# Rows first, normed in groups, modulated in place, with narrow products in quarters of the array

### What is the reference?

```python
mx = (silu(c) @ w_ada + b_ada)                  # 6 * 1024 columns
sh1, sc1, ga1, sh2, sc2, ga2 = split(mx, 6)
csh1, csc1, ... = split(silu(c_ctx) @ w_ada + b_ada, 6)
pc = (rmsnorm(ctx, g_norm1) * (1 + csc1) + csh1) @ w_in
px = (rmsnorm(x, g_norm1) * (1 + sc1) + sh1) @ w_in
g = p[..., OFF_G:OFF_BR] + b_gates              # 16 gate columns
```

### Which lines change?

Loads: the condition, the identity and all ten tiles of rows are queued first, then the parameters, the four quarters of `w_ada` (into four buffers, in the order 0, 2, 1, 3) and the gate columns, which the host now lays out contiguously; the bias rows `ga1b` and `ga2b` come after the weights of values, queries and keys. Rows are squared, scaled and turned in three groups (context, four tiles, four tiles) and evacuated unmodulated into `XT`. The modulation is then applied in place in `XT`, in two halves of the channels. The products with `w_ada` and with the gate columns put four of the eight channel blocks into four groups of 32 columns of the array (`tile_position`), and a product with `group_sum` adds the four partial sums; for the gates that product stands behind the first tile of value rows.

The diff is cut to its core; most removed lines stand in the functions above.

```diff
+    ROWS1 = [(t.cl, j, TT + j) for j in range(2)] + [(t.xl, j, j) for j in range(TT)]
+    GROUPS1 = ((0, 2), (2, 6), (6, 10))
+    ADA1 = (0, 2, 1, 3)
+    ada_w = [as_cols(w) for w in t.wslot + [t.ada_w3]]
+    by_dve = lambda k: k not in (2, 5)
...
+        sp.dma_start(t.cond[0:8, :], rows_of(A["c"])).then_inc(*landed("cond", 0))
+        sp.dma_start(t.cond[8:16, :], A["c_ctx"].rearrange("(r p) -> r p", p=P)).then_inc(*landed("cond", 1))
+        sp.dma_start(t.ident[:, :], C["ident"]).then_inc(*landed("ident"))
+        for j in range(2):
+            sp.dma_start(t.cl[:, j, :], tile_of(ctx_rows, j)).then_inc(*landed(f"rows{TT + j}", "norm1"))
+        for j in range(TT):
+            sp.dma_start(t.xl[:, j, :], tile_of(x_rows, j)).then_inc(*landed(f"rows{j}", "norm1"))
...
+        sp.dma_start(t.group_sum[:, :], C["group_sum"]).then_inc(*landed("constants", 13))
         sp.dma_start(t.bgates[:, :], A["b_gates"].rearrange("o k h -> (k h) o")).then_inc(*landed("bgates"))
+        for u, n in enumerate(ADA1):
+            sp.dma_start(ada_w[u], w_ada[:, :, halves(n)]).then_inc(*landed(f"ada_w{u}"))
+        sp.dma_start(t.wg[:, :, 0:16], A["w_gates"]).then_inc(*landed("w_gates"))
+        sp.wait_ge(*at("ada_filled", 0))
+        sp.dma_start(as_cols(t.wslot[0]), w_in[:, :, OFF_V:OFF_V + 512]).then_inc(*landed("wslot0", "v"))
+        for n in range(2):
+            sp.wait_ge(*at("ada_filled", 1 + n))
+            sp.dma_start(as_cols(t.wslot[1 + n]), w_in[:, :, OFF_QK + n * 512:OFF_QK + (n + 1) * 512]).then_inc(*landed(f"wslot{1 + n}", "qk"))
+        sp.wait_ge(*at("rows_turned", 2, KD - 1))
+        sp.dma_start(RS, C["reset"]).then_inc(*landed("reset"))
         sp.dma_start(t.ga1b[:, :], row_of(A["b_ada"][:, 2 * D:3 * D])).then_inc(*landed("b_ada_rows", 0))
         sp.dma_start(t.ga2b[:, :], row_of(A["b_ada"][:, 5 * D:6 * D])).then_inc(*landed("b_ada_rows", 1))
...
-        sp.wait_ge(*at("rows_turned", 23))
...
     def tensor_program(pe):
...
+        def turn_params(i):
+            src, n = ((t.silu_rows, 16), (t.params1, 64), (t.params2, 72), (t.params3, 76))[i]
             b, free = take(("params", i), ("columns", i))
             pe.wait_ge(*free)
             pe.transpose(psum[b][:, 0:n], src[:, :], t.ident[0:n, 0:n]).then_inc(*up("params_turned", i))
+        def turn_group(g):
+            r0, r1 = GROUPS1[g]
+            pe.wait_ge(*at("rows_scaled", r1 - 1))
+            for k in range(0, KD, 1 if g else 2):
+                b, free = take(("xt", g, k), ("xt_ve" if g and k % 2 else "xt_ac", g, k))
+                pe.wait_ge(*free)
+                for i in range(4):
+                    src, j, _ = ROWS1[r0 + (i if g else i % 2)]
+                    mm = pe.transpose(psum[b][:, blocks(i)], src[:, j, blocks(k if g else k + i // 2)], t.ident[:, :])
+                mm.then_inc(*up("rows_turned", g, k))
+        pe.wait_ge(*at("ident"))
+        pe.wait_ge(*at("cond_silu"))
+        turn_params(0)
+        turn_group(0)
+        turn_group(1)
+        pe.wait_ge(*at("constants"))
+        for i in range(1, 4):
+            turn_params(i)
+        turn_group(2)
         pe.wait_ge(*at("columns", 0))
...
+        for u in range(4):
+            b, free = take(("ada", u), ("ada_rows", u))
             pe.wait_ge(*free)
...
-                mm = pe.matmul(psum[b][0:2, :], t.silu_c[:, k:k + 9:8], w[:, k, :], start=k == 0, stop=k == KD - 1)
...
+            pe.wait_ge(*at(f"ada_w{u}"))
+            for n in range(2):
+                for g in range(4):
+                    k = 2 * g + n
+                    mm = pe.matmul(psum[b][32 * g:32 * g + 32, :], t.silu_pad[:, k, :], ada_w[u][:, k, :], start=n == 0, stop=n == 1, tile_position=(0, 32 * g))
+            mm.then_inc(*up("ada_filled", u))
+            if u % 2:
+                b, free = take(("ada_cols", u // 2), ("mod1", u // 2, "cols"))
                 pe.wait_ge(*free)
...
+                pe.wait_ge(*at("ada_rows", u))
+                for v in range(2):
+                    for j in range(4):
+                        o = 8 * v + 2 * j
+                        mm = pe.matmul(psum[b][:, o:o + 2], t.ada[:, u - 1 + v, blocks(j)], t.group_sum[:, 0:2], start=True, stop=True)
+                mm.then_inc(*up("ada_cols", u // 2))
         pe.wait_ge(*at("w_gates"))
...
+        pe.wait_ge(*at("wg_pad"))
+        pe.wait_ge(*at("xm_ctx", KD - 1))
+        pe.wait_ge(*at("xm_ac"))
+        pe.wait_ge(*at("xm_ve"))
+        for c, cols in SPANS:
+            b, free = take(("gate_parts", c), ("gate_parts", c))
             pe.wait_ge(*free)
...
-                mm = pe.matmul(psum[b][0:16, 0:n], t.wg[:, k, :], t.XT[:, k, c:c + n], start=k == 0, stop=k == KD - 1)
...
+            for n in range(2):
+                for g in range(4):
+                    k = 2 * g + n
+                    mm = pe.matmul(psum[b][32 * g:32 * g + 32, 0:cols], t.wg[:, k, :], t.XT[:, k, c:c + cols], start=n == 0, stop=n == 1, tile_position=(0, 32 * g))
+            mm.then_inc(*up("gate_parts_filled", c))
...
             value_rows(j)
+            if j == 0:
+                for c, cols in SPANS:
+                    b, free = take(("gates", c), ("gate_rows", c))
+                    pe.wait_ge(*free)
+                    pe.wait_ge(*at("gate_parts", c))
+                    pe.matmul(psum[b][0:16, 0:cols], t.group_sum[:, 0:16], gate_parts(c), start=True, stop=True).then_inc(*up("gates_filled", c))
...
+        def squares(g):
+            r0, r1 = GROUPS1[g]
+            for n in range(r0, r1):
+                src, j, row = ROWS1[n]
+                ac.wait_ge(*at(f"rows{row}", "norm1"))
+                if n:
+                    ac.wait_ge(*at("squares", n - 1))
+                ac.activation(t.junk[:, :], src[:, j, :], ACT.Square, accum_out=t.small[:, n:n + 1]).then_inc(*up("squares", n))
+            ac.wait_ge(*at("norm1_ms", g))
+            ac.activation(t.small[:, 32 + r0:32 + r1], t.small[:, 16 + r0:16 + r1], ACT.Sqrt).then_inc(*up("norm1_sd", g))
+        squares(0)
+        squares(1)
+        for k in range(0, KD, 2):
+            ac.wait_ge(*at("rows_turned", 0, k))
+            ac.copy(t.XT[:, k:k + 2, 0:NCTX], filled("xt", 0, k)[:, :].rearrange("p (k n) -> p k n", k=2)).then_inc(*up("xt_ac", 0, k))
+        squares(2)
+        for g in (1, 2):
+            c = SPANS[g][0]
+            for k in range(0, KD, 2):
+                ac.wait_ge(*at("rows_turned", g, k))
+                ac.copy(t.XT[:, k, c:c + 512], filled("xt", g, k)[:, :]).then_inc(*up("xt_ac", g, k))
+        ac.wait_ge(*at("xt_ac"))
+        ac.wait_ge(*at("xt_ve"))
+        for k in range(KD):
+            if k % 4 == 0:
+                ac.wait_ge(*at("mod1", k // 4))
+            if not by_dve(k):
+                o = t.XT[:, k, NCTX:TA]
+                ac.activation(o, o, ACT.Identity, scale=t.mod1[:, 0, k:k + 1], bias=t.mod1[:, 1, k:k + 1]).then_inc(*up("xm_ac", k))
+            o = t.XT[:, k, 0:NCTX]
+            ac.activation(o, o, ACT.Identity, scale=t.mod1[:, 2, k:k + 1], bias=t.mod1[:, 3, k:k + 1]).then_inc(*up("xm_ctx", k))
         for c, n in SPANS:
...
+            ac.wait_ge(*at("gate_parts_filled", c))
+            ac.copy(gate_parts(c), filled("gate_parts", c)[:, 0:n]).then_inc(*up("gate_parts", c))
...
             value_rows(j)
+            if j == 0:
+                ac.wait_ge(*at("bgates"))
+                for c, n in SPANS:
+                    ac.wait_ge(*at("gates_filled", c))
+                    ac.activation(G[:, c:c + n], filled("gates", c)[0:16, 0:n], ACT.Identity, bias=t.bgates[:, 0:1]).then_inc(*up("gate_rows", c))
...
+        def scale_rows(g):
+            r0, r1 = GROUPS1[g]
+            ve.wait_ge(*at("squares", r1 - 1))
+            ve.tensor_scalar(t.small[:, 16 + r0:16 + r1], t.small[:, r0:r1], 1.0 / D, EPS, ALU.mult, ALU.add).then_inc(*up("norm1_ms", g))
+            ve.wait_ge(*at("norm1_sd", g))
+            settle(ve.reciprocal(t.small[:, 48 + r0:48 + r1], t.small[:, 32 + r0:32 + r1]), "norm1_rs", g)
+            for n in range(r0, r1):
+                src, j, _ = ROWS1[n]
+                row = src[:, j, :]
+                ve.tensor_scalar(row, row, t.small[:, 48 + n:49 + n], None, ALU.mult).then_inc(*up("rows_scaled", n))
+        def evacuate_group(g):
+            c = SPANS[g][0]
+            for k in range(1, KD, 2):
+                ve.wait_ge(*at("rows_turned", g, k))
+                ve.tensor_copy(t.XT[:, k, c:c + 512], filled("xt", g, k)[:, :]).then_inc(*up("xt_ve", g, k))
+        ve.wait_ge(*at("params_turned", 0))
+        ve.wait_ge(*at("silu_pad_zero"))
+        cond_cols = filled("params", 0)[:, 0:16]
+        ve.tensor_copy(t.silu_pad[:, :, 0:2], cond_cols.rearrange("p (v k) -> p k v", v=2))
+        ve.tensor_copy(t.silu_c[:, :], cond_cols).then_inc(*up("columns", 0))
+        scale_rows(0)
+        scale_rows(1)
+        evacuate_group(1)
+        scale_rows(2)
```

(140 more changed lines are left out.)

### What did one profiled run look like?

How to read it: one execution, slowest core, us unless ns; L and a number is a source line. 1 busy time by engine, 2 the same in 40 slices (tenths; PEclk the granted TensorE clock), 3 DMA queues, 4 the chain that set the end, 5 groups by cost and what they waited for, 6 DMA issues and landing times.

```text
span 2141.9 us, 21409 instructions
## 1 busy us (share of the span) xinstructions
PE 1962.6 (92%) x8674; PEld 1470.8 (69%) x8674; DVE 1243.3 (58%) x1432; ACT 840.9 (39%) x1092; POOL 210.5 (10%) x113
## 2 busy tenths in 40 slices
PE   6999978788999999895699999999986999999998
PEld 1444548776566666773488888888865888876786
DVE  1249868941111111547688989898974275894335
ACT  3221135321010110253487878888764322324310
POOL 0100015100000000001211211111210000300003
PEclk9999999889899999996799999999996999999999
DMA  7312030621110112235699999999975111111221
GB/s 278 124 43 79 0 101 1 209 89 59 40 40 20 59 40 75 84 150 202 225 366 389 391 401 378 404 390 400 387 261 180 40 40 40 40 40 40 102 95 79
DMA packets 104212, 341.68 MB, mean 160 GB/s; under 512 B 9201, under 2 KB 42965, under 8 KB 79538
## 3 DMA queue, kind: packets, MB, share of 16 engines
q1 hardware_dynamic: 93266, 313.48, 38.4%
q0 software_dynamic: 4608, 16.78, 3.1%
q10 hardware_dynamic: 6240, 10.05, 1.3%
HBM read 314.84 MB, written 25.21 MB: 159 GB/s over the span
## 4 chain that ended last, share of the span: by engine, by line
PE 69%; DVE 10%; ACT 3%; DMA 2%; issue 2%; ACTq 0%; DVEq 0%
PE bank L916 7%; PE bank L918 7%; PE bank L917 7%; PE bank L796 5%; PE bank L959 4%; PE bank L960 4%; PE bank L961 4%; PE bank L693 3%; PE bank L694 3%; PE bank L695 3%; DVE expert_w_lo L1860 2%; PE bank L1100 2%; PE bank L1102 2%; PE bank L1101 2%; PE bank L838 1%
## 5 line engine op out<-in xcount | busy, mean ns | idle before, releaser
L1860 DVE TENSOR_TENSOR expert_w_lo<-wslot,expert_w_hi 128x2048 fp32r<-128x2048 f32 x188 | 422.1, 2283 | 18.5 <-ACT expert_w_hi L1354 18.2
L1354 ACT CAST expert_w_hi<-wslot 128x2048 fp32r<-128x2048 f32 x192 | 358.5, 1913 | 42.9 <-DMA wslot<-in_experts 42.5
L916 PE MATMUL bank<-expert_w_hi,expert_xT_hi 128*128 128x512 f32 x512 | 202.0, 394 | 5.4 <-DVE expert_xT_lo L1864 5.4
L918 PE MATMUL bank<-expert_w_hi,expert_xT_lo 128*128 128x512 f32 x512 | 200.4, 392 | 0.0
L917 PE MATMUL bank<-expert_w_lo,expert_xT_hi 128*128 128x512 f32 x512 | 200.2, 391 | 0.0
L959 PE MATMUL bank<-XFT_hi,block_w_hi 128*128 128x512 f32 x416 | 170.9, 411 | 5.1 <-DVE block_w_lo L1901 3.7
L960 PE MATMUL bank<-XFT_lo,block_w_hi 128*128 128x512 f32 x416 | 166.2, 400 | 0.0
L961 PE MATMUL bank<-XFT_hi,block_w_lo 128*128 128x512 f32 x416 | 166.1, 399 | 0.0
L693 PE MATMUL bank<-XT_hi,slot_part 128*128 128x512 f32 x320 | 132.9, 415 | 1.5 <-DVE FT L1769 1.5
L694 PE MATMUL bank<-XT_lo,slot_part 128*128 128x512 f32 x320 | 126.5, 395 | 0.0
L695 PE MATMUL bank<-XT_hi,slot_part 128*128 128x512 f32 x320 | 126.5, 395 | 0.0
(11 more groups left out here) (413 smaller groups left out, 3684.1 us busy)
## 6 DMA issues: line engine op xcount, KB each, us to landing
wslot<-in_experts SPq DMA_DIRECT2D x192, 1024.0 KB, 10.2
wslot<-in_w_in SPq DMA_DIRECT2D x26, 1024.0 KB, 5.2
wslot<-in_w_ada SPq DMA_DIRECT2D x4, 2048.0 KB, 14.1
FT<-in_w_ada SPq DMA_DIRECT2D x8, 1024.0 KB, 6.6
wslot<-in_w_in SPq DMA_DIRECT2D x3, 2048.0 KB, 13.5
x_rows<-in_x SPq DMA_DIRECT2D x8, 512.0 KB, 12.6
H<-in_w_ada SPq DMA_DIRECT2D x4, 1024.0 KB, 5.4
wslot<-ld_rows SPq DMA_DIRECT2D x2, 2048.0 KB, 9.2
```

What stands on the lines that cost most here:

```text
L916: pe.matmul(bank[:, :], x_hi[:, kk, :], t.e_hi[r][:, k, :], start=kk == 0, stop=False)
L918: mm = pe.matmul(bank[:, :], x_lo[:, kk, :], t.e_hi[r][:, k, :], start=False, stop=kk == KD - 1)
L1354: ac.copy(t.e_hi[r][:, :, :], e_raw[r]).then_inc(*up("e_hi", n))
L1860: ve.tensor_tensor(t.e_lo[r][:, :, :], e_raw[r], t.e_hi[r][:, :, :].bitcast(F32), ALU.subtract).then_inc(*up("e_lo", n))
```

### How long did it take before?

| what | before |
|---|---|
| median of 3 runs | 2143.95 us (2143.63 to 2146.61) |
| profiled execution, its own time | 2143.2 us |
| its span in the trace | 2141.9 us |
| PE busy | 1962.6 us (92%) |
| DVE busy | 1243.3 us (58%) |
| ACT busy | 840.9 us (39%) |
| PE busy, 40 to 60 us | 13.00 of 20 us, granted clock 0.74 |
| DMA, 20 to 40 us | 396 GB/s |
| DMA, 100 to 120 us | 0 GB/s |

### What did the forecast say?

The prediction took the serial start to be bound by loads, then a chain, with TensorE nearly continuous afterwards. Value rows at 58.5 instead of 88.11 us save 29.5 us, less 2 is 27.5 us: 2116.5 us, range 2109 to 2126 us.

### What happened to the run time?

Faster: a run takes 1.0% less time than it did.

The changed kernel takes 2122.78 us (median of four runs, 2119.78 to 2124.93) against 2143.79 us before in the same series: a ratio of 0.9899, 95% interval 0.9882 to 0.9917, so 21 us faster.

The account below looks back on a forecast made before the run.

Parts of the forecast that it names:

- What is saved ahead of the value rows moves the end: Serial start before value rows at 88.11 us: TensorE is nearly continuous after, so the end moves by as much.
- the sum of parts behind the first value tile: Behind the first value tile: adding up the gate parts gives back about 2 us.
- the wait for them stayed: Ahead of the packed rows: the wait of 3.26 us should stay, its chain also waiting on evacuated value rows.
- The last weights land near 40 us and set the last modulation product, done near 43.6 us: End of loads: last quarter of modulation weights lands near 40 us, then its product takes 3.6 us.
- The terms given for the landing: Loads: start about 4 us sooner and drop 1 MB of bias rows, some 3 us at 396 GB/s.
- Copying, turning and adding the columns takes 4 us: After the last modulation product: copying, turning and adding up the columns takes 4 us.
- The last scalings in place take 3 us: Ahead of the gates: last in-place scalings take 3 us, at 0.68 us for a row tile of the same size.
- The gates take 7.5 us instead of 19.05 us: Gate product: two and a half quartered products, 5 us at full clock, 9 us at half, about 7.5 us mixed.
- The terms as said: Path to the gates: last weights near 40 us, then 3.6, 4 and 3 us; gates start near 51 us.
- A clock that stays at half speed behind the quartered products: Value products: clock stays at 0.50, their 55.20 us double, about 2172 us; called the strongest way to the other side.
- A gate chain that paces the packed rows: Packed rows: if the gate chain paces them, 6 us are lost and the kernel ends near 2122 us.

### Why was the prediction right, and where its terms were off?

The direction and the range held: 2116.5 us was said, within 2109 to 2126 us, and 2122.78 us came. The main cause of the measured 21 us is that the products with `w_ada` and with the gate columns run in four column groups at once: in the new order that is worth 23.5 us, 15.4 us by the modulation and 8.1 us by the gates. The new order of loads, norm and turning gains nothing by itself, and is what lets the shorter products count; with them it is worth 16.9 us:

| | whole products | quartered products |
|---|---|---|
| order of before | 2143.79 to 2144.12 us | 2139.68 us |
| new order | 2146.32 us | 2122.78 us |

Alone, the new order changed the time by less than the runs resolve (ratio 0.9996 to 1.0019), and the quarters gained 4.4 us; together they gained 21 us. TensorE works in order: once rows load first, the turned rows stand ahead of the modulation products, which started at 34 to 35 us instead of 17.16 us. Whole, they ended at 63.2 us; in quarters, at 46.6 us. In the old order the last rows landed just before 44.83 us and the first were turned only at 55.49 us, so shorter modulation products merely waited for loads, 8.74 us ahead of the last quarter. TensorE's timeline of the kernel before:

```profile
55.49 0.66 PE L598 MATMUL bank<-ident,ctx_rows 128*128 128x128 f32 x2 [6.14 <-issue]
```

Point by point:

- *What is saved ahead of the value rows moves the end.* Right. Value rows started 24.96 us sooner, less 2.25 us for the sum of parts behind the first value tile (2 us was said); the packed rows came 22.45 us sooner, and the wait for them stayed (3.32 us after 3.26 us).
- *The last weights land near 40 us and set the last modulation product, done near 43.6 us.* The wrong mechanism, and 3 us short. The terms given for the landing, 4 us and 3 us off 44.83 us, come to 38 us and not to 40 us. The last load landed near 41.3 us (queued at 20.93 us, 20.4 us to landing), but the product began at 44.72 us and ended at 46.6 us, with no wait for a load. TensorE's own order set it: the last group of rows, which VectorE scaled only at 25.80 us, behind its evacuation of the group before, was turned from 28.60 us at a granted clock of 0.56, and the third product ran at 0.57. With three of the four weight loads left out, 6 MB less, the products still began behind the turned rows, 8 us after their weights had landed, and took 11.67 us instead of 11.66 us.
- *Copying, turning and adding the columns takes 4 us.* It took 3.35 us, to 49.96 us.
- *The last scalings in place take 3 us.* Mis-sized: 6.1 us, from 49.96 us to the gates' start at 56.03 us. GpSimd's memsets, released by the same signal as the modulation, slowed three scalings from 2.26 us to 5.82 us. With the memsets held back the three took 2.26 us again, ScalarE's scalings ended last, the step took 3.4 us, and value rows started at 60.29 us instead of 63.15 us. So 2.7 us of the step are the memsets'. In the old order the memsets ran from 66.64 us and met only VectorE's last evacuation, which took its usual 0.81 us.
- *The gates take 7.5 us instead of 19.05 us.* 7.19 us, right. With the gates whole the kernel took 2130.91 us.

The terms as said add up to 50.6 us for the gates' start, and it came 5.4 us later: 3.0 us by TensorE's order, 2.7 us by the memsets and 0.4 us by ScalarE's scalings, less 0.65 us at the columns.

The prediction named two ways to miss. A clock that stays at half speed behind the quartered products, for about 2172 us, did not come: the 128 value products took 55.46 us in all, and 55.20 us before. A gate chain that paces the packed rows, for about 2122 us, names nearly the measured time, but that is chance: the wait for the packed rows was 3.32 us, no longer than before, and the time was lost ahead of the gates and behind the packed rows.

Behind them a further 2 us were given back: TensorE's granted clock in the first 11 us of queries and keys was 0.74, and 1.00 before, after waits of nearly one length. The windows of the changed kernel, then of the kernel before (stretch, length, busy time of PE, PEld, DVE, ACT, POOL, granted clock, DMA share, GB/s):

```profile
124.00:135.00 11.00, 10.88 (x28) 5.37 (x29) 0.49 (x1) 0.26 (x1) 0.00 (x0) 0.74 0.55 191
```

```profile
146.50:157.50 11.00, 10.93 (x34) 5.36 (x35) 0.49 (x1) 0.59 (x1) 0.00 (x0) 1.00 0.56 191
```

Beside the ten turned blocks of packed rows that each window counts, 18 products were begun in 11 us instead of 24, and the first 224 of that stage took 91.77 us instead of 89.57 us. The length of the wait doesn't tell when the clock falls: in the same stretch of the five other kernels that were run it was 0.73 after a wait of 3.16 us and 0.84 after waits of 3.17, 3.21, 3.30 and 3.35 us. What made it fall was not tried.

From the product behind these 224 to the end the changed kernel's profiled execution took 1901.6 us and that of the kernel before 1905.2 us, on the same work; the profiled executions of all seven kernels lie between 1901.6 and 1905.9 us there. So the profiled pair is 19.8 us apart at that product and 23.4 us at the end, and the medians are 21.0 us apart.

### What carries over to other kernels?

When loads are reordered, ask what the in-order engine now does first, and what that pushes behind it: moving one serial stretch under the loads can put another in its place, and only shortening that one brings the gain. A product with few weight columns is worth splitting by the contracted blocks over column groups of the array, with one small product to add the parts. Look at what else a signal releases: background memsets that start on the same event as the critical work of VectorE should be held until it is done.

### What did the runs show of the hardware?

- Four column groups ran at once: 16 passes took 1.89 us at full clock, and the whole product of the same work 7.03 us, a factor of 3.7. The Trainium skill, "TensorE: Matmul & The Clock Gate", section "Why this matters for your kernels", gives 2.38 times for three groups of 32 columns that run at once; the trace agrees that groups run at once, and no run here used three.
- VectorE's scalings of 128x1024 f32 in place took 0.81 us each alone (2.26 us for three) and 1.73, 1.73 and 2.52 us beside GpSimd's memsets (5.82 us for three). Of the four memsets of 36x1280, 1.16 us each alone, two took 1.70 us beside the scalings. The Trainium skill, "SBUF — State Buffer", section "Who interferes with whom", says that VectorE's fast two-port mode and GpSimd take a port pair in turns, each holding it for a whole instruction. The slower rows on both sides agree with that; which port it was no run here shows.
- Shorter products were followed by a lower clock: in the old order the quartered modulation products left TensorE waiting 8.74 us for a load, with a granted clock of 0.60 in the product ahead of that wait and 0.50 behind it. The product of the columns then took 6.96 us at 0.50, and the gates started 3 us later than with whole products, which ran at 1.00 without a wait between them. That the waits lowered the clock is read from this order of events; it was not tried by itself.
